# High and low own rows side by side in one tile, and raw weights in five single-unit buffers

### Which function is being tuned?

```python
h = rmsnorm(x, g_pre)
xc, bg, cg, zc, q, k, v, za, ga, gb = jnp.split(jnp.einsum('btd,de->bte', h, w_in), SPLIT_IDX, axis=-1)
ua = jax.nn.silu(zc) * short_gated_conv(xc, bg, cg, w_conv)   # bg * causal depthwise conv3(cg * xc)
ya = jnp.einsum('btc,cd->btd', ua, w_proj_conv)
o  = sliding_window_attention(rope(q), rope(k), v, sinks)
yb = jnp.einsum('bta,ad->btd', jax.nn.silu(za) * o, w_proj_attn)
merged = jax.nn.sigmoid(ga) * ya + jax.nn.sigmoid(gb) * yb
return x + rmsnorm(jnp.einsum('btd,de->bte', merged, w_out), g_post)
```

### What was edited?

One tile `h_both` (low and high rows in two halves, each with its halo) becomes three: `h_hi` as before, `h_lo_hi` with, for each k tile, two halo columns, the 256 low own rows and the 256 high own rows on end, and `h_lo_halo` with the low rows of the halo tile. The high own rows are thus held twice: two ScalarE copies make the second set and a third copies the two halo columns. A wide unit's 512 numbers now come from one run, and its output is written in one run. The raw weights have room for five single units in place of three pairs, and each unit is a load of its own (512 KB), which waits until the unit five before it is split.

```diff
-RAW_PAIRS = 3
+RAW = 5
...
-        w_raw = sbuf("w_raw", [P, RAW_PAIRS, 2, COLS])
+        w_raw = sbuf("w_raw", [P, RAW, COLS])
         w_hi = sbuf("w_hi", [P, BUFS, COLS], F32R)
         w_lo = sbuf("w_lo", [P, BUFS, COLS], F32R)
-        h_both = sbuf("h_both", [P, 2, KT, HALO + T], F32R)
+        h_hi = sbuf("h_hi", [P, KT, HALO + T], F32R)
+        h_lo_hi = sbuf("h_lo_hi", [P, KT, TAPS - 1 + 2 * T], F32R)
+        h_lo_halo = sbuf("h_lo_halo", [P, KT, HALO], F32R)
...
-        h_lo, h_hi = h_both[:, 0, :, :], h_both[:, 1, :, :]
-        m_hi, m_lo = h_hi[:, :, 0:T], h_lo[:, :, 0:T]
+        OWN = TAPS - 1
+        h_lo_own, h_hi_own = h_lo_hi[:, :, OWN:OWN + T], h_lo_hi[:, :, OWN + T:OWN + 2 * T]
+        m_hi, m_lo = h_hi[:, :, 0:T], h_lo_own
+
+        def h_lo_tile(t):
+            return h_lo_halo[:, :, :] if t == 0 else h_lo_own[:, :, (t - 1) * P:t * P]
...
-            def load_pair(pair):
-                sp.dma_start(w_raw[:, pair % RAW_PAIRS, :, :], weights[PAIRS[pair]].rearrange("p (a n) -> p a n", a=2))\
-                    .then_inc(w_loaded[pair % RAW_PAIRS], 16)
+            def load_unit(unit):
+                if unit >= RAW:
+                    sp.wait_ge(w_lo_ready, unit - RAW + 1)
+                side = slice(unit % 2 * COLS, (unit % 2 + 1) * COLS)
+                sp.dma_start(w_raw[:, unit % RAW, :], weights[PAIRS[unit // 2], :, side])\
+                    .then_inc(w_loaded[unit % RAW], 16)
 
             def load_x(t):
                 sp.dma_start(input_rows(t), x[t * P:(t + 1) * P, :]).then_inc(x_loaded[t], 16)
 
             for unit in range(2):
                 load_x(TILE_ORDER[unit])
-                sp.dma_start(w_raw[:, 0, unit, :], weights[PAIRS[0], :, unit * COLS:(unit + 1) * COLS])\
-                    .then_inc(first_loaded[unit], 16)
-            load_pair(1)
+                load_unit(unit)
+            for unit in (2, 3):
+                load_unit(unit)
             load_x(TILE_ORDER[2])
-            load_pair(2)
-            sp.wait_ge(w_lo_ready, 2)
-            load_pair(RAW_PAIRS)
+            for unit in range(4, 8):
+                load_unit(unit)
             sp.dma_start(rope[:, :, :, :], tables.rearrange("p (t a d) -> p t a d", t=TILES, a=2))\
                 .then_inc(consts_loaded, 16)
             sp.dma_start(taps[:, :, :], w_conv).then_inc(consts_loaded, 16)
             sp.dma_start(sink[:, :], sinks.broadcast_to([P, HEADS])).then_inc(consts_loaded, 16)
             sp.dma_start(mask[:, :, :], masks[:, P:].rearrange("p (b k) -> p b k", b=BLOCKS + 1))\
                 .then_inc(consts_loaded, 16)
-            for pair in range(RAW_PAIRS + 1, UNITS // 2):
-
-                sp.wait_ge(w_lo_ready, 2 * (pair - RAW_PAIRS) + 2)
-                load_pair(pair)
+            for unit in range(8, UNITS):
+                load_unit(unit)
...
-            def feature_unit(unit, dst, cols):
+            def feature_unit(unit, dst):
 
                 wait_weights(unit)
                 hi, lo = parts(unit, KT)
+                rows_hi, rows_lo = h_hi[:, :, HALO - OWN:HALO + T], h_lo_hi[:, :, 0:OWN + T]
                 for kt in range(KT):
-                    for n, (w, moving) in enumerate(((lo, h_hi), (hi, h_lo), (hi, h_hi))):
-                        ins = nc.tensor.matmul(dst, w[:, kt, :], moving[:, kt, cols],
+                    for n, (w, moving) in enumerate(((lo, rows_hi), (hi, rows_lo), (hi, rows_hi))):
+                        ins = nc.tensor.matmul(dst, w[:, kt, :], moving[:, kt, :],
...
-                    both = (bank(use).rearrange("p (a n) -> p a n", a=2), hi[:, kt, :], h_both[:, :, kt, own])
+                    both = (bank(use), hi[:, kt, :], h_lo_hi[:, kt, OWN:OWN + 2 * T])
                     small = (bank(use)[:, 0:T], lo[:, kt, :], h_hi[:, kt, own])
                     for n, (dst, w, moving) in enumerate((small, both) if kt else (both, small)):
                         ins = nc.tensor.matmul(dst, w, moving, start=kt == 0 and n == 0, stop=kt == KT - 1 and n == 1)
                 ins.then_inc(unit_done, 1)
 
-            def slab(unit, s, t, dst, a_hi, a_lo, cols):
+            def slab(unit, s, dst, a_hi, a_lo):
 
                 hi, lo = parts(unit, 2)
                 for a in range(2):
                     kt = 2 * s + a
                     for n, (left, w) in enumerate(((a_lo, hi), (a_hi, lo), (a_hi, hi))):
-                        ins = nc.tensor.matmul(dst, left[:, kt, cols], w[:, a, :],
+                        ins = nc.tensor.matmul(dst, left[:, kt, :], w[:, a, :],
                                                start=kt == 0 and n == 0, stop=kt == KT - 1 and n == 2)
                 return ins
 
-            def slab_unit(unit, s, use, a_hi, a_lo, cols_of):
+            def slab_unit(unit, s, use, sides):
                 wait_weights(unit)
                 for t in range(TT):
                     if s == 0:
                         wait_bank(use + t)
-                    ins = slab(unit, s, t, bank(use + t), a_hi, a_lo, cols_of(t))
+                    ins = slab(unit, s, bank(use + t), *sides(t))
                 ins.then_inc(unit_done, 1)
+
+            def rows(t):
+                return h_hi[:, :, own_cols(t)], h_lo_tile(t + 1)
...
-                    ins = nc.tensor.matmul(bank(USE_GA[0] + t), h_lo[:, 2 * unit + a, own_cols(t)], hi[:, a, :],
+                    ins = nc.tensor.matmul(bank(USE_GA[0] + t), h_lo_tile(t + 1)[:, 2 * unit + a, :], hi[:, a, :],
...
-                slab_unit(unit, s, USE_Q + TT * half, h_hi, h_lo, own_cols)
+                slab_unit(unit, s, USE_Q + TT * half, rows)
                 if unit == Q + 2:
                     transpose_k()
                 if unit == Q + 6:
                     transpose_q(0)
             for s in range(SLABS):
-                slab_unit(GA[1] + s, s, USE_GA[1], h_hi, h_lo, own_cols)
+                slab_unit(GA[1] + s, s, USE_GA[1], rows)
                 if s in (0, 2):
                     transpose_q(1 + s // 2)
+            pe.wait_ge(conv_rows_ready, 3)
             for unit in range(CONV, ZA):
                 c, which = divmod(unit - CONV, 4)
                 use = USE_CONV + unit - CONV
                 if which < 2:
                     wait_bank(use)
-                    feature_unit(unit, bank(use)[:, 0:T + 2], slice(HALO - 2, HALO + T))
+                    feature_unit(unit, bank(use)[:, 0:T + 2])
...
-                pair = unit // 2
-                if pair == 0:
-                    act.wait_ge(first_loaded[unit], 16)
-                else:
-
-                    act.wait_ge(w_loaded[pair % RAW_PAIRS], 16 * (pair // RAW_PAIRS + (pair % RAW_PAIRS > 0)))
+                act.wait_ge(w_loaded[unit % RAW], 16 * (unit // RAW + 1))
                 wait_unit(unit - BUFS)
-                copy(w_hi[:, unit % BUFS, :], w_raw[:, pair % RAW_PAIRS, unit % 2, :]).then_inc(w_hi_ready, 1)
+                copy(w_hi[:, unit % BUFS, :], w_raw[:, unit % RAW, :]).then_inc(w_hi_ready, 1)
...
+
+            def conv_rows_hi(half):
+                tiles = slice(half * SLABS, (half + 1) * SLABS)
+                copy(h_hi_own[:, tiles, :], f32(h_hi[:, tiles, HALO:HALO + T])).then_inc(conv_rows_ready, 1)
+
+            def conv_rows_halo():
+                act.wait_ge(h_ready, TT * TILES)
+                copy(h_lo_hi[:, :, 0:OWN], f32(h_lo_halo[:, :, HALO - OWN:HALO])).then_inc(conv_rows_ready, 1)
...
+                if now in (Q + 1, Q + 2):
+                    conv_rows_hi(now - Q - 1)
+                if now == Q + 4:
+                    conv_rows_halo()
...
```

More of the change, by code:

```diff
@@ L191, in build @@
         gpost_loaded = sem("gpost_loaded")
-        first_loaded = [sem(f"first_loaded{i}") for i in range(2)]
-        w_loaded = [sem(f"w_loaded{i}") for i in range(RAW_PAIRS)]
+        w_loaded = [sem(f"w_loaded{i}") for i in range(RAW)]
         w_hi_ready = sem("w_hi_ready")
@@ L207, in build @@
         h_ready = sem("h_ready")
+        conv_rows_ready = sem("conv_rows_ready")
         kv_ready = sem("kv_ready")
@@ L423, in kv_tile @@
                         kt = SLABS * (unit - KV) + a
-                        for m, (left, w) in enumerate(((h_lo, hi), (h_hi, lo), (h_hi, hi))):
-                            ins = nc.tensor.matmul(dst, left[:, kt, token_cols(t)], w[:, a, :],
+                        tile_hi, tile_lo = h_hi[:, :, token_cols(t)], h_lo_tile(t)
+                        for m, (left, w) in enumerate(((tile_lo, hi), (tile_hi, lo), (tile_hi, hi))):
+                            ins = nc.tensor.matmul(dst, left[:, kt, :], w[:, a, :],
                                                    start=kt == 0 and m == 0, stop=kt == KT - 1 and m == 2)
@@ L533, in _ @@
                     wait_weights(s)
-                    ins = slab(s, s, t, bank(USE_GA[0] + t), h_hi, h_lo, own_cols(t))
+                    ins = slab(s, s, bank(USE_GA[0] + t), *rows(t))
                 ins.then_inc(unit_done, 1)
@@ L567, in _ @@
                 group, s = divmod(unit - GB, SLABS)
```

(11 more changed lines are left out.)

### Where does the old version spend its time?

The page is one execution under the profiler, slowest core; times in us unless marked ns, Lnnn a source line. Parts: engine busy times, 40 slices in busy tenths (PEclk is TensorE's granted clock), DMA queues, the critical chain, the costliest instruction groups (busy, mean ns, idle before and its releaser), DMA issues.

```text
span 300.8 us, 4379 instructions; the slowest of 8 cores (298.7 to 300.8 us)
## 1 busy us (share of the span) xinstructions
PE 289.6 (96%) x1657; PEld 253.0 (84%) x1657; DVE 229.1 (76%) x391; ACT 174.8 (58%) x293; POOL 4.8 (2%) x20
## 2 busy tenths in 40 slices
PE   4899999999999999999999999999999999999992
PEld 2779988879999999999999988888888888888881
DVE  1587747997989598989798989999995548646615
ACT  2568536546486768686666676955975443533420
POOL 1100000000000000000000000000000000000001
PEclk9799999999999999999999999999999999999998
DMA  6997662564545433334444444344468564453003
GB/s 119 303 325 270 252 200 89 163 248 150 223 158 170 139 142 139 143 139 160 147 169 169 167 157 156 142 139 145 161 255 270 169 249 150 143 212 135 0 0 141
DMA packets 8516, 51.22 MB, mean 170 GB/s; under 512 B 1328, under 2 KB 1456, under 8 KB 2864
## 3 DMA queue, kind: packets, MB, share of 16 engines
q1 hardware_dynamic: 8352, 50.95, 49.0%
q10 hardware_dynamic: 144, 0.00, 0.0%
HBM read 49.90 MB, written 1.05 MB: 169 GB/s over the span
## 4 chain that ended last, share of the span: by engine, by line
PE 85%; DVE 7%; DMA 4%; ACT 1%; issue 1%; DVEq 0%; SPq 0%; POOLq 0%; POOL 0%; ACTq 0%
PE ring_ps L348 27%; PE ring_ps L339 22%; PE ring_ps L325 15%; PE side_ps L348 7%; DMA w_raw<-weights 4%; PE ring_ps L425 3%; PE side_ps L457 3%; PE side_ps L482 2%; DVE w_lo L812 2%; PE side_ps L468 2%; DVE att L809 1%; DVE qu L812 1%; DVE kk L812 1%; PE ring_ps L391 1%; PE side_ps L382 1%
## 5 line engine op out<-in xcount | busy, mean ns | idle before, releaser
L606 ACT ACTIVATE w_hi<-w_raw 128x1024 fp32r<-128x1024 f32 x90 | 93.8, 1055 | 63.6 <-PE ring_ps L348 35.1
L812 DVE TENSOR_TENSOR w_lo<-w_raw,w_hi 128x1024 fp32r<-128x1024 f32 x90 | 108.8, 1221 | 19.0 <-ACT w_hi L606 18.3
L339 PE MATMUL ring_ps<-h_both,w_hi 128*128 128x512 f32 x192 | 69.3, 398 | 0.0
L348 PE MATMUL ring_ps<-w_hi,h_both 128*128 128x512 f32 x176 | 55.8, 392 | 0.0
L339 PE MATMUL ring_ps<-h_both,w_lo 128*128 128x256 f32 x192 | 49.8, 280 | 0.0
L325 PE MATMUL ring_ps<-h_both,w_hi 128*128 128x258 f32 x256 | 46.1, 281 | 0.0
L339 PEld LDWEIGHTS ring_ps<-h_both,w_hi 128*128 128x128 f32 x192 | 35.8, 188 | 6.5
L325 PEld LDWEIGHTS ring_ps<-h_both,w_hi 128*128 128x128 f32 x256 | 39.3, 188 | 0.3
L348 PEld LDWEIGHTS ring_ps<-w_hi,h_both 128*128 128x128 f32 x176 | 33.0, 188 | 6.8
L339 PEld LDWEIGHTS ring_ps<-h_both,w_lo 128*128 128x128 f32 x192 | 36.3, 189 | 1.3
L325 PE MATMUL ring_ps<-h_both,w_lo 128*128 128x258 f32 x128 | 36.1, 282 | 0.0
(11 more groups left out here) (122 smaller groups left out, 400.0 us busy)
## 6 DMA issues: line engine op xcount, KB each, us to landing
w_raw<-weights SPq DMA_DIRECT2D x44, 1024.0 KB, 5.1
x_rows<-x SPq DMA_DIRECT2D x2, 512.0 KB, 8.4
w_raw<-weights SPq DMA_DIRECT2D x2, 512.0 KB, 10.5
out<-zc SPq DMA_DIRECT2D x4, 256.0 KB, 2.1
zc<-x SPq DMA_DIRECT2D x1, 512.0 KB, 14.0
prob<-g_post SPq DMA_DIRECT2D x1, 512.0 KB, 7.0
mask<-masks SPq DMA_DIRECT2D x1, 384.0 KB, 9.2
rope<-tables SPq DMA_DIRECT2D x1, 192.0 KB, 6.6
```

The source lines that it names most:

```text
L339: ins = nc.tensor.matmul(dst, w, moving, start=kt == 0 and n == 0, stop=kt == KT - 1 and n == 1)
L348: ins = nc.tensor.matmul(dst, left[:, kt, cols], w[:, a, :], start=kt == 0 and n == 0, stop=kt == KT - 1 and n == 2)
L606: return nc.scalar.activation(dst, src, ACT.Copy)
L812: return nc.vector.tensor_tensor(dst, a, b, ALU.subtract)
```

### How fast was the old version?

| what | before |
|---|---|
| time, three runs | 301.8, 303.05 and 334.6 us (median 303.05) |
| the profiled execution: time, span | 302.54 us, 300.8 us |
| granted TensorE clock, eight cores | 0.990 to 1.000 |
| TensorE matmuls busy | 289.6 us (96%) |
| VectorE busy | 229.1 us (76%) |
| ScalarE busy | 174.8 us (58%) |
| transfers | 51.22 MB, mean 170 GB/s |
| chain that ended last | PE 85%, DVE 7%, DMA 4% |

### Did it help?

Run time went up by 1.1%.

| what | before | after |
|---|---|---|
| time, median of five runs | 301.8 us | 305.5 us (305.16 to 306.92) |
| ratio of the times | 1 | 1.0113, 95% interval 1.0086 to 1.014 |
| profiled execution: time, span | 302.54, 300.8 us | 305.5, 303.8 us |
| TensorE matmuls busy | 289.6 us | 294.0 us |
| VectorE, ScalarE busy | 229.1, 174.8 us | 229.0, 176.8 us |

A forecast was written before the change was run, and what follows sets the result against it. TensorE, busy 96% of the span, was taken to bound the kernel. From 303.05 us the wide units' 1.4 us gain came off, copies, loads and row starts counting nothing: 301.6, stated as 301.4 us for scatter, between 299.8 and 303.2.

The forecast's parts named there:

- The 512-number matmul that reads a single run takes 389 ns, that with two runs 398; 9 ns times 192.: In the 24 wide units on TensorE, reading one run instead of two saves 9 ns a matmul, 1.7 us in all.
- the gain of 1.4 us: The 1.7 us saving in the wide units, taken as 1.4 us because modelled durations of overlapping matmuls may overstate it.
- The new start of a row, two numbers off the old grid, should cost nothing.: Row starts: feature units already begin there, their 258 numbers taking 281 ns against 280 for 256; no cost.
- The base: Time of the kernel before from which the gain was subtracted: 303.05 us.
- late tables and loads (306 us): Tables behind one more weight-ring wait delay VectorE's k and v work, smaller loads come late; about 306 us; over 2% slower: 0.04.
- TensorE bounds the kernel: TensorE is busy 96% of the span; only what shortens its own stream, or starves it, moves the end.
- The two large ScalarE copies: About 1.06 us each, placed where ScalarE waits 1.58 us for TensorE, so off the path.
- the load order: Weight loads of 512 KB issued one by one; TensorE stayed busy during a 2.17 us ScalarE wait; nothing expected.

### Why was the prediction wrong?

**The main cause.** The kernel became 1.13% (3.4 us) slower because the change moved tiles in SBUF. The operand that a matmul holds and the one that it moves no longer start at the same place modulo 256 bytes, or start 8 bytes off the grid. With the starts put back where they had been, and the rest of the change kept (one run, unit loads, both large copies), the kernel took 302.97 us, ratio 1.0011 (0.9981 to 1.004) to the kernel before, and every stretch between the third slab unit and the last matmul had its old length to 0.01 us: the whole loss is gone. The reverse shows it too: the kernel before with 64 unused bytes put behind the row tile, and no other edit, was 0.37% slower.

In a kernel of bare matmuls of 512 fp32r numbers, the distance from one to the next was 227 ns where both operands start alike modulo 256 bytes and 229 to 233 ns where they don't. The largest single part of the loss follows from that. The projections hold `ua` and `qu`, which the changed kernel has 64 bytes past the weights modulo 256. The bare matmuls took 7.47 us for 32 with such starts and 7.25 with equal ones, so the 192 of the projections should take (7.47 - 7.25) x 6 = 1.3 us more, and that stretch took 1.18 us longer (45.68 us against 44.50). It has the same 45.68 us in the kernel before with the 64 bytes.

**"The 512-number matmul that reads a single run takes 389 ns, that with two runs 398; 9 ns times 192."** This step failed first: the gain of 1.4 us was nothing. The two groups differed in more than the number of runs. In a slab the 512-number matmuls follow each other; in a wide unit they alternate with ones of 256. Bare pairs of 512 and 256 take 353.4 ns with two runs and 353.1 with one, and the changed kernel with its tiles back on the old starts has 398 and 280 ns in the wide units, the means of the kernel before. That the 398 ns are no fixed price of two runs could be read in the trace of before. All its wide units read two runs, and from its first matmul to what follows one takes 2.77 to 2.79 us right behind another wide unit, 2.81 behind the matmuls of scores or of attention outputs, 2.82 behind a feature unit and 2.86 to 2.90 behind the transposes of probabilities. The forecast gain was 1.4 us over 24 units, or 0.06 us a unit, no more than these differences.

**"The new start of a row, two numbers off the old grid, should cost nothing."** Also wrong, and here the loss comes in: the new starts, of the rows and of the tiles behind them, cost the whole 1.13%. The step was read from the feature units, which moved 258 numbers from a start two numbers before the grid at 281 ns against 280 for 256. Those units move the rows; the slabs hold them, and the price is in the pairing of the two operands. The bare matmul takes 231 ns with the held operand 8 bytes off, 233 with the moved one off and 233 with both.

**What was left out.** The prediction asked only what the changed reads cost. It did not ask what a tile of another size does to the addresses of the tiles behind it, and 1.18 of the 3.0 us between the spans arose in the projections, which read none of the changed tiles. The base was off too: 303.05 us was the median of three times, and over five it is 301.8.

The way to slower that the prediction named, late tables and loads (306 us), ended near the measured time by chance. TensorE's waits were 4.0 us in all, 5.6 before, and the kernel before with its loads cut into single units, and nothing else, had a ratio of 0.9997 (0.9971 to 1.0024) with 14,853 packets in place of 8,516. The Trainium skill ("SBUF — State Buffer", Terms) says that DMA and engine accesses use separate SBUF ports and cannot conflict; the slab matmuls of that run, still 389 ns, agree.

**What held.** TensorE bounds the kernel, and its own stream sets the time: its busy time grew by 4.4 us and the span by 3.0. The two large ScalarE copies and the load order cost nothing that can be measured.

**What stays open.** How the two operands get in each other's way isn't shown, only that their relative start matters. The rule of the bare matmuls also doesn't give the whole loss matmul by matmul. In the changed kernel the slab matmuls that hold high rows and move low weights have both operands 128 bytes past a multiple of 512, as before, and yet went from 389 to 394 ns, and from 227.4 to 231.6 ns to the next one; their neighbours hold the low rows that lie 8 bytes and more off. So a badly placed operand slows more matmuls than its own, and the 0.48 us more of the second gates and 0.42 of the output slabs come in part from there; why isn't shown.

Nor are the wide units explained. Their length depends on what stands ahead of them, and it moves with tiles that they don't read: with the later tiles of the changed kernel moved by 64 bytes the wide matmuls went from 399 and 282 to 396 and 280 ns, by the means (3 + 2) ns x 192 or about 1 us, and with those of the kernel before moved they went from 398 to 401 ns. The bare pairs didn't show a cost of their own starts. No run changed only what precedes a unit.

### What carries over to other kernels?

When a tile changes its size, list the addresses of all the tiles behind it. For fp32r matmuls of 512 numbers keep the operands that a matmul holds and moves at equal starts modulo 256 bytes, each row of them too, and give a row of odd length padding rather than let it drift: here that was worth 1.1%. Then measure, since a badly placed operand also slowed matmuls beside its own. A difference between two groups of matmuls is not the price of the one feature in which you are interested until the groups differ in nothing else: here a difference of 9 ns was taken for the price of a second run, and the bare pairs gave 0.3 ns. If a group of instructions that a change doesn't touch has a new mean duration, look at placement first.

### What did the runs show of the hardware?

- For fp32r matmuls of 512 numbers with a new held operand each time: 227 ns from start to start with equal starts modulo 256 bytes, 232 to 233 ns half way apart, 233 ns with the held one 64 bytes ahead, and 229 ns with it 64 bytes behind. The order matters: 64 ahead and 64 behind differ by 4 ns.
- The Trainium skill ("TensorE: Matmul & The Clock Gate", Step-by-step: what each phase is for) says that TensorE has two independent SBUF read ports and that loading the next weights doesn't steal read bandwidth from the running matmul. The bare matmuls differ by 3% (227 to 233 ns) with the starts of the two operands and nothing else, so here the measurement decides: the distance between matmuls does depend on where the held operand starts relative to the moved one. That it is the two reads that collide wasn't measured.
- A moved operand of two runs of 256 fp32r numbers costs the same as one run of 512 (353.4 and 353.1 ns for the pair with a matmul of 256).
- Loads of 512 KB in place of 1 MB, with 14,853 packets in place of 8,516, didn't slow TensorE (slab matmuls 389 ns in both, ratio of the times 0.9997).
- In slabs, a held operand that starts 128 bytes past the moved one's start modulo 256, and not level with it, slowed its own matmul (233.3 ns to the next, against 227.6) and the one ahead of it, during which it is loaded (232.9 ns, against 229.2).
- A unit of alternating 512- and 256-number matmuls took 2.77 to 2.90 us in one and the same kernel, by what TensorE did just ahead of it.
